# One inference step of a hybrid attention and expert layer: small rows turned after three tiles, uneven selection rounds, query tables copied piece by piece, and an index copied before its product

### What is the reference?

```python
mod = silu(c) @ w_ada + b_ada                      # 6 parts: sh1, sc1, g1, sh2, sc2, g2
h = rms_norm(x, norm1_g) * (1 + sc1) + sh1
qa, ka, va, qi, ki, wi, qb, kb, vb, gl = split(h @ w_in)
# mixer A: an indexer scores the keys, each query keeps min(256, L/4) of them, softmax over those
score = sum_h wi * relu(qi . ki);  keep = top_k(score);  o_a = softmax(qa . ka | keep) @ va
# mixer B: stick breaking
z = qb . kb / sqrt(d);  att = exp(log_sigmoid(z) + sum of log_sigmoid(-z) over the keys between)
o_b = att @ vb
x = x + g1 * ((sigmoid(gl_0) * (o_a @ w_branch_a) + sigmoid(gl_1) * (o_b @ w_branch_b)) @ w_out)
h = rms_norm(x, norm2_g) * (1 + sc2) + sh2
x = x + g2 * experts(h)        # 16 experts, two of one group per token
```

### What was edited?

- **Front.** SP starts the load of `const_f` first. POOL instead of ACT starts the five loads of the small rows, and starts `rot` only when the second slab has landed. PE turns the small rows after three of the five tiles instead of before the first; the order of the banks moves with it, and DVE reads them after all five tiles. In the modulation DVE does its two prompt blocks before the sample part, and PE's first projection waits for the sample part only at the sample tile. `const_b` is loaded one slab later.
- **Rounds.** The 16 rounds of mixer B are done 2 after each of units 0 to 3, 1 after each of units 4 to 11 and none after units 12 to 15.
- **Tables.** POOL clears both tables ahead of mixer A, after the indexer (`relu_used`) and its last table stores (`tables_zero`). DVE copies one piece after each maximum of units 0 to 15: 8 pieces of `qa_bd`, then 8 of `qb_bd` (there were 16 smaller ones).
- **Units.** POOL copies the target index before the product, once the scatter before has landed.

```diff
@@ -439 +439 @@
         plan_next("s9T")
-        plan_next("rows")
         for t in range(NT):
+            if t == 3:
+                plan_next("rows")
             for h in range(2):
@@ -583 +584 @@
         gate_used, up_used, down_used = sem("gate_used"), sem("up_used"), sem("down_used")
-        wr_ld, brb_ld = sem("wr_ld"), sem("brb_ld")
+        wr_ld, tables_zero = sem("wr_ld"), sem("tables_zero")
         idx_in_ready, idx_out_ready, hx_ld, x_full, hxT_ready = (
@@ -641 +642 @@
         def _(sp):
+            sp.dma_start(view(O_CF, NCF), a["const_f"]).then_inc(c_ld, 16)
             for t in range(NT):
@@ -653 +655 @@
                         sp.dma_start(xb[w], a[n_][0, XB].rearrange("(c p) h d -> p c (h d)", p=P)).then_inc(xb_ld, 16)
-                if n == NSLAB:
+                if n == NSLAB + 1:
                     sp.dma_start(view(O_CB, NCB // 2), a["const_b"]).then_inc(cb_ld, 16)
@@ -700 +702 @@
             g = nc.gpsimd
+            for n_, at in (("b_ada", 0), ("norm1_g", 48), ("norm2_g", 56)):
+                row = a[n_].rearrange("a (r n) -> (a r) n", n=P)
+                pool.dma_start(rows_t[at:at + row.shape[0]], row).then_inc(rows_ld, 16)
+            pool.wait_ge(rows_zero, 1)
+            for i, n_ in enumerate(("qn_g", "kn_g")):
+                pool.dma_start(rows_t[64 + i:65 + i, 0:HD], a[n_]).then_inc(rows_ld, 16)
+            pool.wait_ge(slab_ld[1], 16)
             pool.dma_start(rot, a["rotary"]).then_inc(rot_ld, 16)
@@ -736 +745 @@
             pool.wait_ge(m9_st[1], 64)
+            pool.wait_ge(relu_used, 4)
+            own(g.memset(view(O_IX + 2560 + 4096, 1024), 0.0))
+            own(g.memset(view(O_F + 4096, 1024), 0.0))
+            own.settle()
+            pool.sem_inc(tables_zero, 1)
@@ -798 +812 @@
                     gather(bass.ds(u + 2, 1), u + 3)
+                    hold(y_st, u * 16 + 16)
+                    g.tensor_copy(idx_out, ids[:, bass.ds(u, 1), 1:2].rearrange("p j a -> p (j a)")).then_inc(idx_out_ready, 1)
                     hold(yw_ready, u + 1)
-                    hold(y_st, u * 16 + 16)
                     hold(g2_ld, u * 16 + 16)
                     g.tensor_tensor(yj, yw, g2_rows, ALU.mult).then_inc(yj_ready, 1)
+                    hold(idx_out_ready, u + 1)
                     hold(yj_ready, u + 1)
                     pool.sem_inc(yw_free, 1)
-                    g.tensor_copy(idx_out, ids[:, bass.ds(u, 1), 1:2].rearrange("p j a -> p (j a)")).then_inc(idx_out_ready, 1)
-                    hold(idx_out_ready, u + 1)
                     pool.indirect_dma_start(y_halves, bass.IndirectOffsetOnAxis(ap=idx_out, axis=0), yj, None,
@@ -837 +851 @@
             act.dma_start(c9[1:NCOND, :], a["c_sample"]).then_inc(c9_ld, 16)
-            act.dma_start(view(O_CF, NCF), a["const_f"]).then_inc(c_ld, 16)
-            for n_, at in (("b_ada", 0), ("norm1_g", 48), ("norm2_g", 56)):
-                row = a[n_].rearrange("a (r n) -> (a r) n", n=P)
-                act.dma_start(rows_t[at:at + row.shape[0]], row).then_inc(rows_ld, 16)
-            act.wait_ge(rows_zero, 1)
-            for i, n_ in enumerate(("qn_g", "kn_g")):
-                act.dma_start(rows_t[64 + i:65 + i, 0:HD], a[n_]).then_inc(rows_ld, 16)
             act.wait_ge(c9_ld, 32)
@@ -1142 +1149 @@
-            r = result(dve, "rows")
-            own(v.tensor_copy(norm1T, r[:, 48:56]))
-            own(v.tensor_scalar(gains[:, 0:AH, :], bcast(r[:, P:P + HD], [P, AH, HD], 1), HD ** -0.5, None, ALU.mult))
-            own(v.tensor_copy(gains[:, AH:AH + AKV, :], bcast(r[:, P + HD:2 * P], [P, AKV, HD], 1)))
-            own(v.tensor_copy(g9, r[:, 2 * P:4 * P].rearrange("p (i n) -> p i n", i=2)))
-            own.settle()
-            dve.sem_inc(free[place["rows"][0]], 1)
             for t in range(NT + 1):
@@ -1159 +1159 @@
                     read(("h1T", t - 1, 1), v.tensor_copy(hT[:, 4:8, P * (t - 1):P * t], r.rearrange("p (k q) -> p k q", k=4)))
+            r = result(dve, "rows")
+            own(v.tensor_copy(norm1T, r[:, 48:56]))
+            own(v.tensor_scalar(gains[:, 0:AH, :], bcast(r[:, P:P + HD], [P, AH, HD], 1), HD ** -0.5, None, ALU.mult))
+            own(v.tensor_copy(gains[:, AH:AH + AKV, :], bcast(r[:, P + HD:2 * P], [P, AKV, HD], 1)))
+            own(v.tensor_copy(g9, r[:, 2 * P:4 * P].rearrange("p (i n) -> p i n", i=2)))
+            own.settle()
+            dve.sem_inc(free[place["rows"][0]], 1)
             for half in range(2):
@@ -1170 +1177 @@
                     was_read(dve, ("h1T", t, half))
+                for k in (4 * half + 2, 4 * half + 3):
+                    v.tensor_scalar(hT[:, k, 0:SEQ], hT[:, k, 0:SEQ], modT[:, 1, k, 0:1], modT[:, 0, k, 0:1], ALU.mult,
+                                    ALU.add).then_inc(hT_dve, 1)
                 hs = hT[:, ks, SEQ:TOK].rearrange("p k (b s) -> p k b s", s=DEC_S)
...
                 v.tensor_tensor(hs, hs, bcast(modT[:, 0, ks, 1:NCOND], wide, 3), ALU.add).then_inc(hT_dve, 1)
-                for k in (4 * half + 2, 4 * half + 3):
-                    v.tensor_scalar(hT[:, k, 0:SEQ], hT[:, k, 0:SEQ], modT[:, 1, k, 0:1], modT[:, 0, k, 0:1], ALU.mult,
-                                    ALU.add).then_inc(hT_dve, 1)
             dve.wait_ge(rot_ld, 16)
@@ -1249 +1256 @@
             lead = len(rounds) - NU
+            turns = [2, 2, 2, 2, 1, 1, 1, 1, 1, 1, 1, 1, 0, 0, 0, 0]
+            first = [lead + sum(turns[:i]) for i in range(NU + 1)]
+            assert first[NU] == len(rounds)
             top_rounds(0, lead)
@@ -1270 +1280 @@
                             ins.then_inc(later_ready, 1)
-                    top_rounds(lead + i, lead + i + 1)
+                    top_rounds(first[i], first[i + 1])
                 u = i - 2
@@ -1284 +1294 @@
-            own(v.memset(view(O_IX + 2560 + 4096, 1024), 0.0))
-            own.settle()
-            for r_ in range(REP):
-                for g in range(AKV):
-                    dst = qa_bd[HD * g:HD * g + HD, :, HD * g + DEC_S * r_:HD * g + DEC_S * r_ + DEC_S]
-                    src = featT[HD * g:HD * g + HD, r_, SEQ:TOK].rearrange("p (b q) -> p b q", b=DEC_B)
-                    own(v.tensor_copy(dst, src))
-            own.settle()
-            dve.sem_inc(qabd_ready, 1)
+            def sample_query(n):
+                if n == 0:
+                    dve.wait_ge(tables_zero, 1)
+                k, h = n % 4, n // 4 % 2
+                hs = slice(HD * h, HD * h + HD)
+                if n < 8:
+                    dst = qa_bd[hs, :, HD * h + DEC_S * k:HD * h + DEC_S * k + DEC_S]
+                    src = featT[hs, k, SEQ:TOK]
+                else:
+                    dst, src = qb_bd[hs, :, k, DEC_S * h:DEC_S * h + DEC_S], qbT[hs, k, SEQ:TOK]
+                own(v.tensor_copy(dst, src.rearrange("p (b q) -> p b q", b=DEC_B)))
+                if n == 7:
+                    own.settle()
+                    dve.sem_inc(qabd_ready, 1)
+                if n == 15:
+                    own.settle()
+                    dve.sem_inc(qbbd_ready, 1)
@@ -1309 +1328 @@
                     dve.sem_inc(nmax_ready, 1)
+                    if i < 16:
+                        sample_query(i)
                 if 1 <= i <= NA:
@@ -1348 +1369 @@
-            own(v.memset(view(O_F + 4096, 1024), 0.0))
-            own.settle()
-            for b in range(DEC_B):
-                for hh in range(2):
-                    own(v.tensor_copy(qb_bd[HD * hh:HD * hh + HD, b, :, DEC_S * hh:DEC_S * hh + DEC_S],
-                                      qbT[HD * hh:HD * hh + HD, :, SEQ + DEC_S * b:SEQ + DEC_S * b + DEC_S]))
-            own.settle()
-            dve.sem_inc(qbbd_ready, 1)
             def b_keys(i, pairs):
@@ -1636 +1648 @@
-            pe.wait_ge(rows_ld, 80)
-            b = may_fill("rows")
-            tr(b[:, 0:P], rows_t, ident)
-            for i in range(2):
-                mm(b[:, P + HD * i:P + HD * i + HD], bcast(ident[:, 64 + i], [P, P], 1), rows_t[:, 0:HD], start=True, stop=True,
-                   skip_group_check=True)
-                for j in range(4):
-                    r_ = 56 + 4 * i + j
-                    last = mm(b[32 * j:32 * j + 32, P * (2 + i):P * (3 + i)], bcast(ident[:, r_], [P, 32], 1), rows_t,
-                              start=True, stop=True, skip_group_check=True)
-            filled("rows", last)
             def ada(i, used=1):
@@ -1670 +1670 @@
             for t in range(NT):
+                if t == 3:
+                    pe.wait_ge(rows_ld, 80)
+                    b = may_fill("rows")
+                    tr(b[:, 0:P], rows_t, ident)
+                    for i in range(2):
+                        mm(b[:, P + HD * i:P + HD * i + HD], bcast(ident[:, 64 + i], [P, P], 1), rows_t[:, 0:HD], start=True, stop=True,
+                           skip_group_check=True)
+                        for j in range(4):
+                            r_ = 56 + 4 * i + j
```

(7 more changed lines are left out.)

### What does the profiler show before the change?

The page is one execution under the profiler, slowest core; times in us unless marked ns, Lnnn a source line. Parts: engine busy times, 40 slices in busy tenths (PEclk is TensorE's granted clock), DMA queues, the critical chain, the costliest instruction groups (busy, mean ns, idle before and its releaser), DMA issues.

```text
span 1175.5 us, 21832 instructions
## 1 busy us (share of the span) xinstructions
PE 1067.2 (91%) x8635; PEld 713.6 (61%) x8635; DVE 379.3 (32%) x895; ACT 244.9 (21%) x490; POOL 211.5 (18%) x299
## 2 busy tenths in 40 slices
PE   4899999999979979899999998965999999999992
PEld 4445764456745757577677753434677777767771
DVE  3100838966777656200000002345111111111110
ACT  4111223116746435200000001121010101101010
POOL 0000110200000000030000010011344444444442
PEclk9999999998979989999999999975999999999997
DMA  9542645336000248770120027058798997999974
GB/s 358 212 149 84 233 137 215 121 112 205 1 1 1 72 144 287 230 233 4 40 103 1 1 107 289 37 189 321 264 305 263 323 380 246 346 371 381 380 242 134
DMA packets 103798, 221.06 MB, mean 188 GB/s; under 512 B 9809, under 2 KB 18081, under 8 KB 103382
## 3 DMA queue, kind: packets, MB, share of 16 engines
q1 hardware_dynamic: 89904, 181.33, 42.9%
q0 software_dynamic: 13552, 38.15, 11.1%
q10 hardware_dynamic: 262, 0.47, 0.1%
HBM read 203.43 MB, written 19.13 MB: 189 GB/s over the span
## 4 chain that ended last, share of the span: by engine, by line
PE 81%; DVE 7%; ACT 4%; issue 3%; DMA 2%; POOL 1%; ACTq 0%; DVEq 0%; POOLq 0%
PE ps L2138 17%; PE ps L2029 12%; PE ps L1684 10%; PE ps L2149 9%; PE ps L2040 6%; PE ps L2084 4%; PE ps L1710 3%; PE ps L1729 3%; PE ps L1628 2%; PE ps L1658 2%; PE ps L1811 2%; DMA mem<-in_x_sample 1%; PE ps L2143 1%; ACT mem L981 1%; PE ps L1802 1%
## 5 line engine op out<-in xcount | busy, mean ns | idle before, releaser
L2138 PEld LDWEIGHTS ps<-mem 128*64 128x64 f32 x3584 | 198.5, 138 | 25.0 <-issue 21.6
L2138 PE MATMUL ps<-mem 128*64 128x128 f32 x3584 | 209.5, 275 | 2.3 <-DVE mem L1590 0.9
L2029 PE MATMUL ps<-mem 128*128 128x320 f32 x512 | 139.2, 432 | 1.3 <-DVEq L1388 1.3
L2029 PEld LDWEIGHTS ps<-mem 128*128 128x128 f32 x512 | 97.2, 190 | 41.8 <-issue 1.5
L1684 PE MATMUL ps<-mem 128*128 128x512 f32 (+1 forms) x320 | 113.3, 514 | 1.8 <-ACT mem L941 0.9
L2149 PE MATMUL ps<-mem 128*64 128x512 f32 x448 | 107.1, 596 | 4.2 <-DVE mem L1604 0.8
L1684 PEld LDWEIGHTS ps<-mem 128*128 128x128 f32 x320 | 54.1, 190 | 58.6 <-issue 58.6
L747 POOL TENSOR_TENSOR mem<-mem 128x320 f32<-128x320 f32 x16 | 13.7, 858 | 403.2 <-DVEq L1429 403.2
L1628 PE MATMUL ps<-mem 128*128 128x128 f32 x432 | 66.3, 292 | 19.9 <-DVE mem L1457 7.5
L1426 DVE TENSOR_TENSOR mem<-mem,ps 128x320 f32<-128x320 f32 x32 | 15.6, 488 | 192.9 <-PE ps L2040 192.9
L1602 DVE TENSOR_TENSOR mem<-mem,ps 128x128 f32<-128x128 f32 x56 | 16.1, 288 | 186.8 <-PE ps L2138 186.8
(11 more groups left out here) (298 smaller groups left out, 1249.3 us busy)
## 6 DMA issues: line engine op xcount, KB each, us to landing
mem<-in_w_exp_gate SPq DMA_DIRECT2D x16, 2048.0 KB, 14.7
mem<-in_w_exp_up SPq DMA_DIRECT2D x16, 2048.0 KB, 18.2
mem<-in_w_exp_down SPq DMA_DIRECT2D x16, 2048.0 KB, 23.6
mem<-in_w_ada SPq DMA_DIRECT2D x12, 2048.0 KB, 14.2
mem<-in_w_in SPq DMA_DIRECT2D x9, 2048.0 KB, 14.2
mem<-in_cache_b_k SPq DMA_DIRECT2D x8, 1024.0 KB, 5.6
mem<-in_cache_b_v SPq DMA_DIRECT2D x8, 1024.0 KB, 8.8
mem<-in_w_out SPq DMA_DIRECT2D x2, 2048.0 KB, 11.9
```

What stands on the lines that cost most here:

```text
L2029: last = mm(b[:, 0:320], w[:, k, P * (m % 4):P * (m % 4) + P], hT[:, k, 320 * h:320 * h + 320], start=(k == 0), stop=(k == KD - 1))
L2138: last = mm(b[UNIT * h:UNIT * h + UNIT, 0:P], x_, w[:, k, 256 * h + P * c:256 * h + P * c + P], start=(k == 0), stop=(k == KD - 1), skip_g ...
```

### How fast was the old version?

| | |
|---|---|
| median of 3 runs | 1178.58 us (1177.51 to 1620.38) |
| the profiled execution's own time | 1177.31 us |
| its span, first to last instruction | 1175.5 us |
| mean granted TensorE clock | 0.961 of full speed |
| busy: PE, DVE, ACT, POOL | 1067.2, 379.3, 244.9, 211.5 us |

### What was expected?

It took TensorE to bound the kernel (81% of the chain of waits). Terms -4.7+0.3-3.6+1.25-5.2-0.5 = -12.45 us took the profiled 1177.31 to 1164.9, put at 1165.5 since that execution stood 1.3 under the median; range 1158 to 1175.

### Did it help?

Change in run time: -0.97%.

The changed kernel took 1164.94 us in the median of three runs (1164.84 to 1168.2) against 1178.58 before: a ratio of 0.9903, 95% interval [0.9886, 0.9919]. The ratio comes from the fast runs alone, without the 1620.38 us among the three of before, and is not the quotient of the two medians. Run again on another chip beside the kernel before, it gave 0.9913 [0.9891, 0.9935]. The forecast was 1165.5. The total came out; two of its terms, the front and the copies in the ring, did not.

What follows compares the result with a forecast made beforehand.

Steps and rivals of the forecast that it cites:

- Part 1: Front: the first projection (L1710) starts at 28.5 in place of 33.21, -4.7 us, bounds -2.5 to -7.
- (b): Front, transfer path: `w_in` for the first projection lands at 27.5 to 28.4, at best 0.9 us sooner.
- (a): Front, compute path: first square 3.05 us sooner, unchanged 19.3 us to the second product's end, first projection at 29.0.
- Part 2: Mixer B's uneven rounds: double rounds cost +0.3 us; without rounds in the last four units the tail gains 1.75.
- Part 3: First table, mixer A: tail and earlier start together -3.6 us; copies in the ring +1.25, five of 15 on the path.
- Part 4: Second table, after mixer A: DVE takes the keys 3.4 us sooner and TensorE's slow stretch goes, -5.2 us.
- Part 5: Expert units: Pool's index copy ahead of the product shortens only the last unit, -0.5 us, bounds 0 to -0.8.
- about 8 us earlier: Expected profile sign: mixer A's first maximum comes about 8 us earlier than 336.59.
- The ring: Rival, chance 0.15: all 15 copies on mixer A's path (+3.75), double rounds cost 2, TensorE stays slow after it; 1171.
- The low clock of mixer A's start: Rival, chance 0.05: copies' holes keep TensorE's clock low through mixer A, some 70 us; 1186, slower than before.
- the clock gives more: Rival, chance 0.12: TensorE keeps 2.4 GHz ahead of L1710 (-2) and over 336 to 344 (-2); about 1161.
- The rows on Pool: Rival, chance 0.04: small rows landing after 16 us push the first projection; at 21 the front's gain is gone, 1170.

Runs made afterwards that it cites:

- experiment 9: The changed kernel, but Pool starts `rot` when the third slab (`w_in`) has landed, not the second: 1166.27 us, ratio 0.9911.
- experiment 10: The changed kernel with `const_f` back on ScalarE's queue, the small rows staying on Pool: 1165.99 us, ratio 0.9907.
- experiment 11: The changed kernel with table copies on Pool, `w_in`'s first slab in two transfers, ten unread filler products in each of TensorE's two front holes: 1157.10 us, ratio 0.9850.
- experiment 6: The changed kernel with one selection round after each of mixer B's sixteen units, as before: 1166.89 us, ratio 0.9921.
- experiment 3: The changed kernel with all sixteen table copies done by Pool behind its memsets, none in mixer A's ring: 1164.12 us, ratio 0.9902.
- experiment 4: The changed kernel with both tables cleared and filled by DVE at the two joins, as before: 1169.80 us, ratio 0.9951.
- experiments 8: The changed kernel with table copies on Pool, `w_in`'s first slab in two transfers, twenty unread filler products in each of TensorE's two front holes: 1162.32 us, ratio 0.9885.

### Why was the prediction right, and where not?

**Part 1 was mis-sized: -4.7 forecast, -2.44 in the profile of after, -3.5 to -4.1 in four others.** The step that failed is (b), "the bytes ahead of it are the same, at best 320 KB of `rot` less". It put the landing of `w_in` at 27.5 to 28.4; in the seven profiles of experiment 9 it was 29.0 to 30.1. `rot` did not leave: started when the second slab had landed, it runs just ahead of `w_in`'s end. With it held back the first projection starts at 28.63. That is not the whole cause: before had the bytes of `rot` ahead of `w_in` too, and landed it at 28.4. Why the same bytes land 0.6 us or more later behind the new front stays open. Besides, (a) gave 29.0, and the later of two paths counts, so by its own working the term was -4.2. In the profile of after the late second slab and the slow product behind it took another 1 to 1.6.

Step (a) failed too, without harm. "Moving `rows` inside that changes the order, not the amount" missed that DVE read the rows ahead of the first tile's scaling: 2.5 us (experiment 10). Compute was therefore ready earlier than counted, and the surplus became waiting for slabs. The earlier first square, the origin of my 3.05 us, gave nothing at the first projection (29.41 without it). How much of the front reaches the end is not resolved better than about 3 us; the pause of experiment 11 lies on the way and differs from run to run.

**Part 2 held.** Double rounds and tail: -1.45 forecast, -1.86 in the profile, 1.85 by experiment 6. Another 1.1 that mixer A gains in that experiment, where TensorE's clock at its start is the higher one, was not in the forecast.

**Part 3 held at the join, the ring was under-counted.** Tail and start together gave -1.86 - 2.08 = -3.94 for -3.6 and +0.3. The ring cost 1.73 between the two profiles and 1.71 by experiment 3, for 1.25: seven copies on the path where I took five. By experiment 4 it is 2.62, more than the 2.08 that the first join gave, so moving the first table into the ring was not shown to gain anything.

**Part 4 held.** The first pair scores end at 416.68 in place of 426.32, 9.64 earlier, of which 4.37 were there at mixer A's last copy: -5.27 for -5.2. That 1.8 of it is the clock was my riskiest choice here; experiment 4 brings 4.9 back, 3.4 as the wait and 1.5 besides.

**Part 5 held:** -0.44 for -0.5, by the two profiles; no experiment took it alone.

**The sum.** In the profiled execution -2.16, -3.94, +1.73, -5.27 and -0.44 make -10.1, and SyncE's output came 10.5 earlier, so 0.4 is not accounted for; the last transfers then took 1.4 more. The forecast's -12.45 was 2.5 too much in the front, 0.5 too little for the ring, and 0.6 too little at the join of the mixers. That 1165.5 still met a median of 1164.94 is in part luck: it stands 13.1 us below the median of before, and the ratios of 0.9903 and 0.9913 put the gain at 10 to 11.5 us. The sign "about 8 us earlier" for mixer A's first maximum was missed for the same reason as part 1: it came 6.10 earlier.

**The rivals.** The ring gave back 1.7 to 2.6 of the 3.75 that this rival needs, and none of its other conditions came true. The low clock of mixer A's start did not last longer but shorter: from 6 us ahead of the first maximum to 6 us behind it the granted clock was 0.50 in before (330.6 to 342.6), while in after it was 1.00 up to the first maximum and 0.50 to 0.54 only from 2 to 8 us behind it. So "the clock gives more" came true in part at mixer A's start, with the uneven rounds (experiment 6), and not ahead of L1725. There, experiments 8 and 11 put the low level at some 1.7 us once something filled the holes, close to the -2 that I gave it. The rows on Pool were not late: the last was issued at 3.57 and landed 6.2 later, and TensorE turned them at 14.67 without a wait.

What stays open: why the transfer rate of 4 to 8 us differs so much from run to run (289 and 340 GB/s to 379 and 416 with the same front), why `w_in` lands later behind the new front, and what the pause ahead of mixer B is.

### What carries over to other kernels?

Where a path of compute and a path of transfers meet, shortening the shorter one only turns into a wait, and moving a load to another queue or behind another signal doesn't take its bytes out of the way: ask which transfer it now runs beside. Work that an engine does while another waits is free only if it isn't between two steps of a ring. Here small copies that left a join cost as much in the ring; by the traces an idle engine, Pool, was the better place for them. A hole of TensorE can be paid twice, once as the hole and once as slow products behind it, so filling an unavoidable hole is worth a try, with fillers short enough not to hold up what follows. And a kernel that got faster by more than the trace shows at the place of the change has gained something elsewhere: look for it before you name the cause.
